# Pool weights, scale and their half of the output projection as one matrix; x of the last two tiles on the weights' queue

### Which function is being tuned?

```python
def reference(x, ...):                                   # x: (4, 4096, 1024) float32
    x = x + 0.5 * swiglu(rms_norm(x, norm_ffn1), ffn1_w_gate, ffn1_w_up, ffn1_w_down)   # 1024 -> 2816 -> 1024
    h = rms_norm(x, norm_mix)
    v, gate_b, gate_c, u = split(h @ w_in)               # 512 columns each
    y_a = gate_b * causal_depthwise_conv(gate_c * v, conv_w)
    pooled = multiscale_pool_minus_self(u)               # 4 groups of 128: trailing mean minus the frame
    y_b = einsum("bsgc,gcd->bsgd", pooled, pool_w) * pool_scale
    x = x + concatenate([y_a, y_b]) @ w_out              # 1024 x 1024
    x = x + 0.5 * swiglu(rms_norm(x, norm_ffn2), ffn2_w_gate, ffn2_w_up, ffn2_w_down)
    return rms_norm(x, norm_final)
```

### What does the change do?

Once, in the mixing stage of A and B, the kernel multiplies pool weights (transposed on the host, scaled on ScalarE) with the lower half of the output projection, eight 128x512 products. The result is kept in unused rows of `hid` for A and B, and written to memory and loaded back as a slab for C, D and E. The output projection then reads the pooled values, and the product per tile and group with the pool weights is gone. The slabs of the output projection are split by rows and no longer by columns. The x of D and E is loaded by GpSimd's queue, between slabs 2 and 3 and slabs 3 and 4 of the gate-up stage, and some priorities of the normalisations differ.

```diff
-WO_ORDER = (0, 1, 2, 4, 5, 6, 3, 7)
+WO_ROWS = (8, 9, 10, 11, 0, 1, 2, 3)
+FOLD = 18
...
-        def pool_mm(t, g):
-            W = t.W
+        def fold_part(slot, n):
+
+
+            g, half = n // 2, n % 2
             bank = float_bank()
-            mm_group(bank, W, [(poolw[:, g, :], hid_ap(t, 8 + g))], hid_reg(t, 8 + g) + [("poolw",)], name="poolmm",
-                     floating=True)
-            S.add("act", lambda e, t=t, g=g, bank=bank, W=W: e.mul(out=hid_ap(t, 4 + g), in_=banks[bank][:, 0:W],
-                                                                 mul=pscale[:, g:g + 1]),
-                  reads=[("ps", bank), ("c_pscale",)], writes=hid_reg(t, 4 + g), name="yb", cost=ns_act(W))
-
-        def w_in(tiles):
+            lo = g * 1024 + half * 512
+            mm_group(bank, 512, [(poolw[:, g, :], ring[:, slot, lo:lo + 512])], [("poolw",)] + ring_reg(slot), name="fold")
+            S.add("act", lambda e: e.copy(out=hid[:, FOLD + g, half * 512:half * 512 + 512], in_=banks[bank][:, :]),
+                  reads=[("ps", bank)], writes=fold_reg(g, half), name="foldcopy", cost=ns_act(512))
...
+        def w_in(tiles, folds=False):
             slot_u = load_slab(("win", "u"))
             slots_j = [load_slab(("win", j)) for j in range(4)]
+            slot_p = load_slab(("wo", "pool")) if folds else None
...
                 pooling(t, g, bank)
-                pool_mm(t, g)
...
+                        if folds and early and todo < 8 and 3 * g + q > 0:
+                            fold_part(slot_p, todo)
+                            todo += 1
...
+            if folds:
+                del slab_slot[("wo", "pool")]
+                S.add("sp", lambda e: e.dma_start(out=fold[:, :, :], in_=hid[:, FOLD:FOLD + 4, 0:1024]),
...
+        def load_fold():
+            slot = nxt("slot", NSLOT)
...
+            S.add("pool", lambda e: e.dma_start(out=ring[:, slot, :], in_=fold[:, :, :].rearrange("p g n -> p (g n)")),
...
-                    norm_accum(t, o, late=(12000.0 if len(tiles) > 2 and t is not tiles[0] else 0.0))
+                    norm_accum(t, o, late=(8000.0 if len(tiles) > 2 and t is not tiles[0] else 0.0))
...
-        def end1(t):
-            norm_finish(t, G_FINAL, final=True, step=800.0)
-            if t is A:
-                load_x(Dt, 4)
-                load_x(E, 4)
+        def bring(t, late):
+            load_x(t, 4, "pool")
+            initial_norm(t, late=late, step=300.0)
+
         initial_norm(C)
-        down(2, [A, B], end1)
-        gateup(1, [C, Dt, E], 5, hooks={1: lambda: initial_norm(Dt, late=15000.0, step=300.0), 2: lambda: initial_norm(E, late=33000.0, step=300.0)})
+        down(2, [A, B], lambda t: norm_finish(t, G_FINAL, final=True, step=(300.0 if t is A else 800.0)))
+        gateup(1, [C, Dt, E], 5, hooks={3: lambda: bring(Dt, 6000.0), 4: lambda: bring(E, 18000.0)})
         down(1, [C, Dt, E], lambda t: norm_finish(t, G_MIX))
         w_in([C, Dt, E])
-        w_out([C, Dt, E], lambda t: norm_finish(t, G_FFN2, late=6000.0, step=700.0))
+        w_out([C, Dt, E], False, lambda t: norm_finish(t, G_FFN2, late=8000.0, step=300.0))
```

More of the change, by code:

```diff
@@ L64, in _slab_table @@
         put(("win", j), 8 * 384)
-    for s in range(2):
-        put(("wo", s), 8 * 512)
+    for s in ("conv", "pool"):
+        put(("wo", s), 4 * 1024)
     return tab, off
@@ L99, in _build_wstream @@
     wo = kview(np.asarray(inp["w_out"][0]))
-    for s in range(2):
+    for k, s in enumerate(("conv", "pool")):
         off, n = SLABS[("wo", s)]
-        w[:, off:off + n] = wo[:, :, 512 * s:512 * (s + 1)].reshape(128, n)
+        w[:, off:off + n] = wo[:, 4 * k:4 * (k + 1), :].reshape(128, n)
     return w
@@ L329, in build_program @@
     poolw_d = nc.dram_tensor("poolw", [128, 4, 128], F32, kind="ExternalInput").ap()
+    fold = nc.dram_tensor("fold", [128, 4, 1024], BF16, kind="Internal").ap()
     outT = nc.dram_tensor("outT", [128, DC * TOK], F32, kind="ExternalOutput").ap()
@@ L692, in conv, with fold_reg @@
                 reads=[("t1", tb), ("silu", si)], writes=hid_reg(t, j), name="ya", cost=ns_dve(W))
-        def pool_mm(t, g):
-            W = t.W
+        def fold_part(slot, n):
+            g, half = n // 2, n % 2
             bank = float_bank()
-            mm_group(bank, W, [(poolw[:, g, :], hid_ap(t, 8 + g))], hid_reg(t, 8 + g) + [("poolw",)], name="poolmm",
-                     floating=True)
-            S.add("act", lambda e, t=t, g=g, bank=bank, W=W: e.mul(out=hid_ap(t, 4 + g), in_=banks[bank][:, 0:W],
-                                                                 mul=pscale[:, g:g + 1]),
-                  reads=[("ps", bank), ("c_pscale",)], writes=hid_reg(t, 4 + g), name="yb", cost=ns_act(W))
-        def w_in(tiles):
+            lo = g * 1024 + half * 512
+            mm_group(bank, 512, [(poolw[:, g, :], ring[:, slot, lo:lo + 512])], [("poolw",)] + ring_reg(slot), name="fold")
+            S.add("act", lambda e: e.copy(out=hid[:, FOLD + g, half * 512:half * 512 + 512], in_=banks[bank][:, :]),
+                  reads=[("ps", bank)], writes=fold_reg(g, half), name="foldcopy", cost=ns_act(512))
+        def fold_reg(g, half):
+            return [("hid", FOLD + g, p) for p in HPIECES[half]]
+        def w_in(tiles, folds=False):
             slot_u = load_slab(("win", "u"))
             slots_j = [load_slab(("win", j)) for j in range(4)]
+            slot_p = load_slab(("wo", "pool")) if folds else None
+            todo = 0
             def u_work(t, g):
@@ L732, in w_in, with w_out, weights @@
                 del slab_slot[("win", j)]
-        def w_out(tiles, after):
-            slots = [load_slab(("wo", 0)), load_slab(("wo", 1))]
+            if folds:
+                del slab_slot[("wo", "pool")]
+                S.add("sp", lambda e: e.dma_start(out=fold[:, :, :], in_=hid[:, FOLD:FOLD + 4, 0:1024]),
+                      reads=[r for g in range(4) for h in range(2) for r in fold_reg(g, h)], writes=[("fold",)],
+                      dma_key=("fold", 0), name="stfold", nbytes=128 * 8192)
+        def load_fold():
+            slot = nxt("slot", NSLOT)
+            assert slot not in slab_slot.values()
+            slab_slot["fold"] = slot
+            S.add("pool", lambda e: e.dma_start(out=ring[:, slot, :], in_=fold[:, :, :].rearrange("p g n -> p (g n)")),
+                  reads=[("fold",)], writes=ring_reg(slot), dma_key=("ring", slot, 0), name="ldfold", nbytes=128 * 8192)
+            return slot
+        def w_out(tiles, folded, after):
+            slot_m = None if folded else load_fold()
+            slot_c = load_slab(("wo", "conv"))
+            def weights(o, row):
+                if row < 4:
+                    return ring[:, slot_c, row * 1024 + o * 128:row * 1024 + o * 128 + 128], ring_reg(slot_c)
+                g = row - 8
+                if folded:
+                    return hid[:, FOLD + g, o * 128:o * 128 + 128], fold_reg(g, o // 4)
+                return ring[:, slot_m, g * 1024 + o * 128:g * 1024 + o * 128 + 128], ring_reg(slot_m)
             for t in tiles:
@@ L738, in w_out @@
                 for o in range(8):
-                    slot = slots[o // 4]
-                    oi = o % 4
                     bank = next_bank()
[L742 to L745, removed]
+                    fine = [hid_reg(t, r) + weights(o, r)[1] for r in WO_ROWS]
+                    mm_group(bank, W, [(weights(o, r)[0], hid_ap(t, r)) for r in WO_ROWS], [k for f in fine for k in f],
+                             name="wout", fine_reads=fine if o == 0 else None)
                     S.add("dve", lambda e, t=t, o=o, bank=bank, W=W: e.tensor_tensor(
@@ L748, in w_out @@
                         reads=[("ps", bank)] + x_reg(t, o), writes=x_reg(t, o), name="xadd", cost=ns_dve(W))
-                    norm_accum(t, o, late=(12000.0 if len(tiles) > 2 and t is not tiles[0] else 0.0))
+                    norm_accum(t, o, late=(8000.0 if len(tiles) > 2 and t is not tiles[0] else 0.0))
                 after(t)
-            del slab_slot[("wo", 0)]
-            del slab_slot[("wo", 1)]
+            del slab_slot[("wo", "conv")]
+            if not folded:
+                del slab_slot["fold"]
         S.add("dve", lambda e: e.memset(ones[:, :], 1.0 / D), writes=[("ones",)], name="ones", cost=170)
@@ L781, in load_x @@
                     out=x_ap(t, c, n), in_=xT[:, o0:o0 + n * t.W]),
-                    writes=[r for k in range(n) for r in x_reg(t, c + k)], dma_key=("x", t.xslot, t.xcol, c), name="ldx",
+                    writes=[r for k in range(n) for r in x_reg(t, c + k)], dma_key=("x", t.name, c), name="ldx",
                     nbytes=128 * 4 * n * t.W, extra_deps=after if c == 0 else ()))
@@ L831, in build_program @@
         gateup(1, [A, B], 3, begin=3)
-        load_const(poolw[:, :, :], poolw_d[:, :, :], ("poolw",), 4, eng="pool")
+        load_const(vsb[:, 0, :].rearrange("p (g c) -> p g c", g=4), poolw_d[:, :, :], ("vsb", 0), 4)
```

(23 more changed lines are left out.)

### What does the profiler show before the change?

One profiled execution on the slowest core, in us unless ns is written; L12 is line 12 of the kernel. 1 busy time (PEld: TensorE's weight loads), 2 busy tenths in 40 slices (PEclk: granted clock), 3 DMA queues, 4 the chain that ended last, 5 costly groups with the idle time before them and its releaser, 6 DMA issues.

```text
span 1121.1 us, 17512 instructions; the slowest of 8 cores (1119.3 to 1121.2 us)
## 1 busy us (share of the span) xinstructions
PE 1102.2 (98%) x6400; PEld 626.3 (56%) x6400; DVE 413.4 (37%) x810; ACT 313.6 (28%) x648; POOL 54.2 (5%) x106
## 2 busy tenths in 40 slices
PE   6999999999999999999999999999999999999997
PEld 2654444444444444444446766675676676666656
DVE  3411122248773212132435222222877732222226
ACT  5411111135443114111225211112355421111123
POOL 3000000000000000000000000000000000000000
PEclk9999999999999999999999999999999999999999
DMA  9983221751752645326492762215708716322123
GB/s 194 184 151 69 53 52 27 118 88 35 132 99 38 117 77 126 55 41 115 80 222 88 123 118 52 53 27 92 123 1 134 131 32 120 64 53 53 27 53 151
DMA packets 20242, 99.93 MB, mean 89 GB/s; under 512 B 2752, under 2 KB 2880, under 8 KB 14144
## 3 DMA queue, kind: packets, MB, share of 16 engines
q0 software_dynamic: 14688, 82.98, 43.6%
q1 hardware_dynamic: 5040, 15.31, 4.1%
q10 hardware_dynamic: 432, 0.54, 0.1%
HBM read 172.32 MB, written 8.42 MB: 161 GB/s over the span
## 4 chain that ended last, share of the span: by engine, by line
PE 98%; DMA 1%; ACT 0%; DVE 0%; issue 0%; SPq 0%; DVEq 0%; ACTq 0%
PE ps L461 88%; PE ps L469 9%; DMA xs<-xT 1%; PE ps L509 0%; PE ps L819 0%; PE ps L798 0%; DVE xs L527 0%; ACT sq L483 0%; ACT L516 0%; SPq L780 0%; ACT rstd L516 0%; DVE acc L500 0%; ACT sq L796 0%; DVEq L862 0%; DVE hb L533 0%
## 5 line engine op out<-in xcount | busy, mean ns | idle before, releaser
L461 PE MATMUL ps<-hb,ring 128*128 128x512 bf16 (+2 forms) x3800 | 653.0, 334 | 0.0
L461 PEld LDWEIGHTS ps<-hb,ring 128*128 128x128 bf16 x3800 | 371.8, 98 | 274.8
L461 PE MATMUL ps<-hid,ring 128*128 128x512 bf16 (+2 forms) x1864 | 337.5, 343 | 0.0
L557 DVE TENSOR_TENSOR hid<-silu,ps 128x512 bf16<-128x512 f32 (+2 forms) x226 | 128.5, 571 | 414.1 <-PE ps L461 379.7
L461 PEld LDWEIGHTS ps<-hid,ring 128*128 128x128 bf16 x1864 | 182.5, 98 | 152.6
L554 ACT ACTIVATE silu<-ps 128x512 f32<-128x512 f32 (+2 forms) x226 | 113.5, 505 | 437.2 <-PE ps L461 399.5
L483 ACT ACTIVATE sq<-xs 128x512 bf16<-128x512 f32 (+2 forms) x151 | 77.1, 528 | 275.2 <-DVE xs L614 236.4
L614 DVE SCALAR_TENSOR_TENSOR xs<-ps,xs 128x512 f32<-128x512 f32 (+2 forms) x80 | 46.9, 586 | 163.9 <-PE ps L461 160.4
L442 POOL DMA_DIRECT2D ring<-wst x99 | 52.5, 539 | 1016.1 <-PE ps L461 802.6
L469 PE MATMUL ps<-hb,ring 128*128 128x512 bf16 (+2 forms) x456 | 80.9, 331 | 1.1 <-DVE hb L533 0.9
L533 DVE SCALAR_TENSOR_TENSOR hb<-xs,gains_sb,rstd 128x512 bf16<-128x512 f32 (+2 forms) x128 | 70.7, 614 | 29.8 <-ACT rstd L519 29.8
(11 more groups left out here) (46 smaller groups left out, 201.9 us busy)
## 6 DMA issues: line engine op xcount, KB each, us to landing
ring<-wst POOLq DMA_DIRECT2D x47, 1024.0 KB, 12.3
ring<-wst POOLq DMA_DIRECT2D x32, 704.0 KB, 7.3
xs<-xT SPq DMA_DIRECT2D x12, 512.0 KB, 10.0
ring<-wst POOLq DMA_DIRECT2D x8, 768.0 KB, 10.6
outT<-xs SPq DMA_DIRECT2D x12, 512.0 KB, 8.9
ring<-wst POOLq DMA_DIRECT2D x12, 256.0 KB, 14.1
xs<-xT SPq DMA_DIRECT2D x2, 528.0 KB, 9.1
outT<-xs SPq DMA_DIRECT2D x4, 264.0 KB, 2.1
```

What stands on the lines that cost most here:

```text
L461: ins = pe.matmul(banks[bank][:, 0:W], lhsT=l, rhs=r, start=(i == 0), stop=(i == n - 1))
L557: S.add("dve", lambda e, si=si, bu=bu, W=W, t=t, f=f: e.tensor_tensor(out=hid_ap(t, f), in0=silu[:, si, 0:W], in1=banks[bu][:, 0:W], op=AL ...
```

### How long did it take before?

| | |
|---|---|
| Time, median of 2 | 1123.19 us (1123.07 to 1123.31) |
| The profiled execution's own time | 1123.11 us |
| Its span, slowest core | 1121.2 us (all cores 1119.3 to 1121.2) |
| TensorE busy | 1102.2 us, 98% |
| VectorE, ScalarE busy | 413.4 us (37%), 313.6 us (28%) |
| Chain that ended last | TensorE 98%, DMA 1% |
| Granted TensorE clock, mean of the cores | 0.998 to 0.999 |
| Slabs of weights | 99 DMAs, 83 MB as written |
| Stores of tile A issued | 551.6 to 556.3 us |
| x of tiles D and E issued | 572.5 to 585.1 us |

### What did the forecast say?

The prediction took TensorE to bound the kernel from end to end, busy 98% of the span. Its sum was 1123.2 - 1.8 (merged matrix) - 0.9 (x sooner) = 1120.5 us; it predicted 1120.6 us, range 1118.8 to 1124.0.

### Faster or slower?

Run time went up by 0.54%.

The changed kernel takes 1129.41 us (median of 9 runs), the kernel before 1123.36 us (median of 8): ratio 1.0054, 95% interval 1.0042 to 1.0065. It is about 6 us slower. One run of each, at 1346.6 and 1353.9 us, showed a lower granted clock on one die, and the ratio leaves both out.

The account below looks back on a forecast made before the run.

Parts of the forecast that it names:

- TensorE bounds the kernel, and saved matmuls are saved time: Whole kernel: TensorE busy 98% of the span, never idle in both mixing stages, so the change there saves its matmuls' time.
- forecast net of 1.8 us: Mixing stages: twenty small pool-weight products removed save 3.5 us, eight added 512-column products cost 1.7 us.
- ScalarE exchanges twenty scalings for eight copies and four small ones ... I put both at zero: ScalarE's exchanged work, and the merged matrix's copy to memory and back (1 MB each way, in slack stretches): both cost zero.
- x of D and E sooner saves 0.9 us: Tile D's normalised x: TensorE's four waits of 0.22 us go, as x comes sooner on the weights' queue; 0.9 us saved.
- The way to slower: Tile C's fifth gate-up step: its slab, queued behind stores, lands at 594.5 us, wanted at 589.5; 5 us stall, 1125.5 us.

### Why was the prediction wrong?

The prediction was 1120.6 us, 1118.8 to 1124.0 us; the measured time is 1129.4 us against 1123.4 us before. The main cause is two waits that the change made and the sum had at zero. At the start, since the load of the pool weights had moved to SyncE's queue, ScalarE's scalings of the pool weights came ahead of a normalisation in its order and waited for their load: with that alone left in, beside the merged matrix, the kernel took 1127.6 us, without it 1122.1 us, so 5.5 us. Further on, x of tiles D and E ahead of weights in one queue made the weights late: with that alone left in, the kernel took 1126.4 us for 1122.1 us, so 4.4 us. On one core the two losses add: on core 7 of the changed kernel the start came 5.9 us later and the stretch that holds the x of D and E was 3.7 us longer, while the mixing of C, D and E gave back 1.75 us, together 7.9 of the 8.0 us of its span. The medians add to less than their sum (1129.4 us, where 1122.1 + 5.5 + 4.4 would be 1132.0 us); each loss differs by core and the time is that of the slowest, but why the medians fall short was not tested.

- **TensorE bounds the kernel, and saved matmuls are saved time: right.** Between two marks around the mixing of C, D and E, on the six cores whose chain of waits holds both, the time became 1.75 us shorter (296.61 to 294.86 us), for a forecast net of 1.8 us. With the merged matrix kept, and the early load and the move of x undone, the kernel took 1122.06 us for 1123.93 us; the interval of the ratio, 0.9976 to 0.9996, is -2.7 to -0.4 us and holds it.
- **"ScalarE exchanges twenty scalings for eight copies and four small ones ... I put both at zero": this step failed.** The busy time was right (308.0 us for 313.6 us) and told nothing. What counted was where the four small ones were put: in the first 29 us. The kernel's own list scheduler counts this load as 16 KB at 290 GB/s and 2 us of latency, and so took them for ready, while the load of 256 KB took 19.2 us in the crowded start. On core 7 ScalarE stood 7.2 us, the normalisation of tile B's first half came 8 us later, and TensorE began its steady stretch late, by 3.3 to 5.9 us depending on the core. With the load left in place and only the scalings held back the kernel took 1126.0 us, with the load itself moved 1126.4 us: the order was the cause, not the traffic.
- **x of D and E sooner saves 0.9 us: right in kind on half the cores, and undersized.** On core 0 the stretch between the marks on either side of it became 1.9 us shorter, and with E's x moved behind the weights that it had delayed it became 2.4 us shorter on five of the eight cores. The 0.9 us were four waits of 0.22 us as shown in the trace before, and that is less than they cost, since the profile's modelled length of a matmul covers part of a wait: the pairs start 0.61 us apart, where two such matmuls in a stream need 0.23 us, and D's 32 products went from 5.84 to 3.60 us. Starts, not idle figures, give the price.
- **The way to slower, a slab of weights that waits in its queue behind the stores and lands at 594.5 us for a step at 589.5 us, was named and left out of the sum: this step failed too, for it came true on one core of each pair.** On core 1 the slab was issued at 570.25 us and landed 27.75 us later, at 598.0 us, for a step that could have run at about 593.5 us. Of the figures behind it, that the stores take 22.8 us was too long (the queue's wait ended 14 us after the slab before it), and that the slab takes 15.5 us too short, as three slabs and two tiles' x were let go together. The step also left out what a stop brings: with x moved and the pool weights loaded late, forty matmuls behind 3.3 us of idle time took 11.56 us instead of 8.80, at a granted clock of 0.56 and 0.76 of full speed.
- **The wait that the trace names first was a symptom.** On core 7 the trace puts 3.6 us to the sum of tile E's squares, which stands in TensorE's order ahead of tile C's fifth step. With the pool weights loaded late and the sum held back the kernel took 1126.2 us, the same as without holding it (1126.4 us), and the wait was for that step's slab of weights (5.1 us on core 7). With E's x moved behind the slab as well it took 1120.9 us, and no core had a wait of over 0.6 us there.

These are the two rows that show the slab on core 1 of the changed kernel, in its chain of waits:

```profile
570.25 27.75 DMA ring<-wst
598.14 7.07 PE ps L464 x32
```

Not settled: why the two cores of a pair differ. The Trainium skill, "HBM Reference", in the section on specifications, says that the two cores of a pair share a memory domain's bandwidth. That fits one late core per pair, but no run here had one core of a pair alone, and with E's sum held back both cores of one pair waited (2.0 and 5.1 us), so it is not shown. Nor was E's x tried behind the slab with its sum left early, so how much of the last gain needs the held sum stays open.

### What carries over to other kernels?

A small operation on a slack engine is free only if it is issued late enough: check what stands behind it in that engine's order, and give its load the time that the trace shows for that stretch (19 us here), not the time of a quiet one. Whoever puts a load that must wait into an in-order queue delays everything behind it, so compare each later load's landing with the step that needs it, and put what is needed first ahead, even when both wait for the same event. When a matmul waits, ask before moving it what the next one would wait for.

### What was unexpected of the hardware?

- **One late core per pair.** With the spans of cores 0 to 7 at 1123.3, 1116.7, 1117.1, 1122.1, 1116.4, 1124.1, 1122.6 and 1115.7 us (pool weights late, x on the weights' queue), the loss fell on one of each two neighbours. With E's sum held back as well, the slab behind E's x kept TensorE waiting 0.2, 4.2, 3.6, 0, 3.9, 0, 2.0 and 5.1 us: in three pairs one core waited 0.2 us or less, in the last both waited.
- **A stop of 3.3 to 5.1 us could cost up to 1.8 times itself.** Behind 3.34 us, forty matmuls took 2.8 us longer. Behind a stop of 5.08 us the next 32 matmuls took 9.86 us instead of 7.07, with a granted clock of 0.76 and 0.56 in the two 5 us windows from 590 us, and of 1.00 from 600 us. Stops of 0.2 to 0.6 us on other cores left it at 1.00, and so did one of 3.44 us on core 1 of the changed kernel, so what follows a stop of this length is not the same each time.
